# Six packets of constant products put into TensorE's order of a hybrid layer kernel

## The edit

Six tokens `keep` are put into TensorE's table. Each runs 3 to 6 products of a constant 128 by 128 tile with itself (the identity, or the zeroed state where nothing is loaded yet) and writes a bank whose content nobody reads. The letter says which bank: `t` the bank of the transposes, `a` and `d` that of the next event on A or D. The number after it is the count of products. For `t`, TensorE first waits until the transpose before it has been read out. Nothing else in the five tables is moved.

```diff
--- before.py
+++ after.py
@@ -151,18 +151,18 @@
 PE_ORDER = """
...
+    warm p1 keep.t.4.0 p16 turn.0.0 p3 turn.0.1 p5 turn.0.2 p4 turn.0.3 p9 knT.0.0 p1 knT.0.1 p1 knT.0.2 p2 keep.a.6.1 knT.0.3
+    p1 turn.0.4 p1 Dc.0 E.0 p1 G.0 p1 E.1 keep.t.5.2 p1 G.1 turn.0.5 p1 E.2 p1 G.2 p2 E.3 turn.0.6 G.3 p5 turn.0.7 p13 RS.0.0
+    p15 keep.t.3.3 RS.0.1 p10 Z.0.0 Z.1.0 p1 U.0.0 W.0.0 Z.2.0 U.1.0 W.1.0 U.2.0 Z.3.0 W.2.0 Z.0.1 U.3.0 U.0.1 W.3.0 Z.1.1 Z.2.1
...
+    p2 turn.1.2 p3 turn.1.3 p5 Dc.1 E.4 p2 keep.t.4.4 p3 knT.1.0 p1 knT.1.1 p1 knT.1.2 p1 knT.1.3 p1 G.4 turn.1.4 E.5 p1 G.5 p2
...
+    U.7.1 KS.5 vwT p3 V.5 p3 S.5 p4 KS.6 p3 V.6 p2 S.6 p3 KS.7 nkv p2 nqT p3 qT p1 V.7 p1 keep.d.5.5 ncs.0 RqT RS2 ncs.1 qnT p1
...
@@ -241,7 +241,7 @@
         if kind[0] == "p" and kind[1:].isdigit():
             events += [next(todo) for _ in range(int(kind[1:]))]
         else:
-            events.append((kind, *map(int, numbers)))
+            events.append((kind, *(int(n) if n.isdigit() else n for n in numbers)))
     return events
 
 
@@ -284,6 +284,9 @@
 
 
 T_ORDER = [ev for ev in ORDER["pe"] if ev[0] in ON_T]
+TURNS_BEFORE = {ev: sum(e[0] in ON_T for e in ORDER["pe"][:n]) for n, ev in enumerate(ORDER["pe"]) if ev[0] == "keep"}
+NEXT_A, NEXT_D = ({ev: next(e for e in ORDER["pe"][n:] if e[0] in kinds) for n, ev in enumerate(ORDER["pe"]) if ev[:2] == ("keep", which)}
+                  for kinds, which in ((ON_A, "a"), (ON_D, "d")))
 T_FREED = [sum(to_dve(e) == to_dve(ev) for e in T_ORDER[:n + 1]) for n, ev in enumerate(T_ORDER)]
 
 
@@ -787,6 +790,22 @@
                     pe.wait_ge(zeroed, 1)
                     for n in range(WARM_UP):
                         mm(bank_t[:, 0], g_state[:, 0], flat(g_state), start=True, stop=True)
+                elif kind == "keep":
+
+                    n, left = TURNS_BEFORE[ev], ident[:]
+                    if ev[1] == "a":
+                        spare = take_a(NEXT_A[ev])[:, 0:P]
+                    elif ev[1] == "d":
+                        spare = take_d(NEXT_D[ev])[:, 0:P]
+                    else:
+                        spare = bank_t[:, n % NTB, 0:P]
+                        if n >= NTB:
+                            pe.wait_ge(t_free_dve if to_dve(T_ORDER[n - NTB]) else t_free_act, T_FREED[n - NTB])
+                    if n == 0:
+                        pe.wait_ge(zeroed, 1)
+                        left = g_state[:, 0]
+                    for _ in range(ev[2]):
+                        mm(spare, left, left, start=True, stop=True)
                 elif kind == "part":
                     g, j = ev[1:]
                     name, half, what, us = GROUPS[g]
```

More of the change, by code:

```diff
@@ new lines @@
+    p1 turn.0.4 p1 Dc.0 E.0 p1 G.0 p1 E.1 keep.t.5.2 p1 G.1 turn.0.5 p1 E.2 p1 G.2 p2 E.3 turn.0.6 G.3 p5 turn.0.7 p13 RS.0.0
+    p15 keep.t.3.3 RS.0.1 p10 Z.0.0 Z.1.0 p1 U.0.0 W.0.0 Z.2.0 U.1.0 W.1.0 U.2.0 Z.3.0 W.2.0 Z.0.1 U.3.0 U.0.1 W.3.0 Z.1.1 Z.2.1
+    p1 V.0 U.1.1 U.2.1 S.0 Z.3.1 p2 U.3.1 p1 KS.1 p2 V.1 p1 S.1 p2 KS.2 p2 V.2 p1 S.2 p2 KS.3 p2 V.3 p2 S.3 turn.1.0 p1 turn.1.1
+    p2 turn.1.2 p3 turn.1.3 p5 Dc.1 E.4 p2 keep.t.4.4 p3 knT.1.0 p1 knT.1.1 p1 knT.1.2 p1 knT.1.3 p1 G.4 turn.1.4 E.5 p1 G.5 p2
@@ new lines @@
+    E.6 p1 G.6 turn.1.5 p3 E.7 p1 G.7 turn.1.6 E.8 p1 turn.1.7 p1 KS.4 p4 nh.0 p5 nh.1 p7 RS.1.1 RkT.1 p10 RS.1.0 RkT.0 p4 Z.4.0
+    Z.5.0 p1 U.4.0 W.4.0 Z.6.0 U.5.0 W.5.0 Z.7.0 U.6.0 W.6.0 Z.4.1 U.7.0 U.4.1 W.7.0 Z.5.1 Z.6.1 p1 V.4 U.6.1 U.5.1 S.4 Z.7.1 p1
+    U.7.1 KS.5 vwT p3 V.5 p3 S.5 p4 KS.6 p3 V.6 p2 S.6 p3 KS.7 nkv p2 nqT p3 qT p1 V.7 p1 keep.d.5.5 ncs.0 RqT RS2 ncs.1 qnT p1
+    AT RO qdT ncT.0 ncT.1 ns2.0.2 p9 O p3 ns2.0.1 p1 oT.0 p4 ns2.0.0 p1 ns2.1.1 p1 ns2.1.2 npT.0.0 npT.0.1 p1 npT.0.2 npT.1.0 p1
@@ L166 @@
+    ns2.1.0 npT.1.1 npT.1.2 p1 ns2.2.2 no2.0 ns2.2.1 npT.2.0 p1 ns2.2.0 npT.2.1 npT.2.2 noT.0 p1 npT.3.0 npT.3.1 p3 npT.3.2
+    ns2.3.0 npT.4.0 p1 ns2.3.1 npT.4.1 npT.4.2 p1 ns2.3.2 npT.5.0 npT.5.1 p4 npT.5.2 no2.1 npT.6.0 p1 noT.1 npT.6.1 npT.6.2 p2
+    npT.7.0 p1 npT.7.1 p1 oT.1 npT.7.2 no2.2 no2.3 noT.2 p1 noT.3 p3 oT.2 p14 mT.0 p1 mT.1 p7
 """
```

## The program it belongs to

```python
def _layer(x, p_i, w_in, ...):
    h = x @ w_in
    (ra_q, ra_k, ra_v, ra_z, gd_qkv, gd_beta, gd_a, gd_z,
     ns_q, ns_kc, ns_vc, ns_ks, ns_vs, ns_kw, ns_vw, ns_gate, ns_z, merge) = _split(h, IN_SPLITS)
    ret = _retention(ra_q, ra_k, ra_v)
    o_a = _group_norm(ret) * silu(ra_z)
    gq, gk, gv = _split(silu(_causal_conv(gd_qkv, conv_w)), ...)
    gdn = _gated_delta_net(gq, gk, gv, beta, g)
    o_b = _rms_norm(gdn, gdn_norm_w) * silu(gd_z)
    o_c = _nsa(ns_q, ns_kc, ns_vc, ns_ks, ns_vs, ns_kw, ns_vw, ns_gate, ...) * silu(ns_z)
    g_a, g_b, g_c = split(sigmoid(merge), 3)
    mixed = g_a * (o_a @ w_br_a) + g_b * (o_b @ w_br_b) + g_c * (o_c @ w_br_c)
    ple = sigmoid(x @ w_ple_gate) * (p_i @ w_ple)
    return _layer_norm(ALPHA * x + mixed @ w_out + ple, ln_g, ln_b)
```

## The kernel as it stood

| what | value |
| --- | --- |
| time, median of 3 runs | 565.29 us (561.65 to 596.14) |
| the profiled execution | 561.81 us, span 560.0 us |
| spans of the 8 cores | 550.9 to 560.0 us |
| TensorE (PE) busy | 524.6 us, 94% |
| VectorE (DVE) busy | 372.2 us, 66% |
| ScalarE (ACT) busy | 263.1 us, 47% |
| mean granted TensorE clock, by core | 0.979 to 0.989 |
| chain that ended last | PE 61%, DVE 13%, issue 12%, ACT 6%, DMA 6% |

### One profiled run, no edit

How to read it: one execution, slowest core, us unless ns; L and a number is a source line. 1 busy time by engine, 2 the same in 40 slices (tenths; PEclk the granted TensorE clock), 3 DMA queues, 4 the chain that set the end, 5 groups by cost and what they waited for, 6 DMA issues and landing times.

```text
span 560.0 us, 8397 instructions; the slowest of 8 cores (550.9 to 560.0 us)
## 1 busy us (share of the span) xinstructions
PE 524.6 (94%) x3235; PEld 426.6 (76%) x3235; DVE 372.2 (66%) x731; ACT 263.1 (47%) x384; POOL 78.2 (14%) x71
## 2 busy tenths in 40 slices
PE   7999978999899999989999889998799989999994
PEld 4989866989899889768899879996666556777541
DVE  4368789688835456797639964386689756776314
ACT  4554555432523233547622224337445899992110
POOL 2000043224111002214030241001111000000000
PEclk9999989999899999989999999999799999999999
DMA  8672330535642023302554262439359765664970
GB/s 225 186 239 78 113 112 0 132 104 133 217 84 69 3 73 92 99 38 75 132 139 126 76 150 76 151 121 313 135 188 310 259 240 160 235 202 145 300 275 37
DMA packets 47640, 81.80 MB, mean 146 GB/s; under 512 B 26992, under 2 KB 28016, under 8 KB 47216
## 3 DMA queue, kind: packets, MB, share of 16 engines
q1 hardware_dynamic: 47600, 81.26, 47.4%
HBM read 78.10 MB, written 3.15 MB: 145 GB/s over the span
## 4 chain that ended last, share of the span: by engine, by line
PE 61%; DVE 13%; issue 12%; ACT 6%; DMA 6%; SPq 1%; POOL 1%; DVEq 0%; ACTq 0%
PE acc L754 12%; PE acc L756 11%; PE acc L755 11%; PE acc L845 9%; DMA w_raw_sb<-units 2%; DVE w_both_sb L1380 2%; DVE steps_sb L1474 2%; DVE steps_sb L1472 2%; PE bank_t L777 2%; PE bank_d L1059 2%; PE bank_a L1074 2%; PE bank_a L1065 1%; PE bank_d L993 1%; DMA nsa_dram<-stage_sb 1%; DVE mg_sb L1402 1%
## 5 line engine op out<-in xcount | busy, mean ns | idle before, releaser
L1380 DVE TENSOR_TENSOR w_both_sb<-w_raw_sb,w_both_sb 128x1024 fp32r<-128x1024 f32 x72 | 90.5, 1266 | 56.3 <-ACT w_both_sb L1194 55.9
L1194 ACT ACTIVATE w_both_sb<-w_raw_sb 128x1024 fp32r<-128x1024 f32 x72 | 75.5, 1057 | 57.5 <-DMA w_raw_sb<-units 44.4
L754 PE MATMUL acc<-w_both_sb,x_hi_sb 128*128 128x256 f32 (+1 forms) x294 | 92.4, 314 | 3.9 <-DVE w_both_sb L1380 2.5
L754 PE MATMUL acc<-x_hi_sb,w_both_sb 128*128 128x512 f32 (+2 forms) x224 | 90.1, 402 | 5.5 <-DVE w_both_sb L1380 5.5
L756 PE MATMUL acc<-w_both_sb,x_lo_sb 128*128 128x256 f32 (+1 forms) x294 | 87.4, 297 | 0.0
L755 PE MATMUL acc<-w_both_sb,x_hi_sb 128*128 128x256 f32 (+1 forms) x294 | 87.2, 297 | 0.0
L756 PE MATMUL acc<-x_hi_sb,w_both_sb 128*128 128x512 f32 (+2 forms) x224 | 84.4, 377 | 0.0
L755 PE MATMUL acc<-x_lo_sb,w_both_sb 128*128 128x512 f32 (+2 forms) x224 | 84.3, 376 | 0.0
L754 PEld LDWEIGHTS acc<-w_both_sb,x_hi_sb 128*128 128x128 f32 x294 | 56.2, 191 | 9.6 <-DVE w_both_sb L1380 3.8
L755 PEld LDWEIGHTS acc<-w_both_sb,x_hi_sb 128*128 128x128 f32 x294 | 56.2, 191 | 2.9 <-issue 1.7
L756 PEld LDWEIGHTS acc<-w_both_sb,x_lo_sb 128*128 128x128 f32 x294 | 56.1, 191 | 1.7
(11 more groups left out here) (302 smaller groups left out, 946.4 us busy)
## 6 DMA issues: line engine op xcount, KB each, us to landing
w_raw_sb<-units SPq DMA_DIRECT2D x48, 512.0 KB, 5.2
w_raw_sb<-halves SPq DMA_DIRECT2D x42, 512.0 KB, 5.4
x_raw_sb<-halves SPq DMA_DIRECT2D x32, 512.0 KB, 5.9
x_raw_sb<-x_t SPq DMA_DIRECT2D x8, 256.0 KB, 8.6
w_sb<-w SPq DMA_DIRECT2D x2, 1024.0 KB, 7.0
x_raw_sb<-x_t SPq DMA_DIRECT2D x4, 512.0 KB, 5.1
nsa_dram<-stage_sb SPq DMA_DIRECT2D x4, 256.0 KB, 3.7
kv_c_sb<-nsa_dram SPq DMA_DIRECT2D x16, 64.0 KB, 3.4
```

The costliest lines, as they stand in the source:

```text
L754: mm(dst, left_hi, right_hi, start=first, stop=False, skip_group_check=True)
L1194: act.activation(w_h, w_r, ACT.Copy).then_inc(w_hi_done, 1)
L1380: dve.tensor_tensor(w_l, w_r, w_h.bitcast(F32), ALU.subtract).then_inc(w_split, 1)
```

## A guess before measuring

The prediction took TensorE to bound the kernel, busy 94% of the span. A win of 4 us and a loss of 4 us summed to no change: 564.5 us, likely between 559 and 570 us.

## On the chip

Run time went up by 0.69%.

| what | before | after |
| --- | --- | --- |
| time, median | 564.18 us (561.23 to 609.18) | 566.95 us (565.0 to 568.47) |
| ratio to before | | 1.0069, 95% interval 1.0046 to 1.0091 |
| the profiled execution | 561.81 us | 566.26 us, span 564.5 us |
| spans of the 8 cores | 550.9 to 560.0 us | 553.8 to 564.5 us |
| mean granted TensorE clock, by core | 0.979 to 0.989 | 0.975 to 0.992 |

What follows compares the result with a forecast made beforehand.

Steps and rivals of the forecast that it cites:

- TensorE would stand still from E.1 to the end of VectorE's read of turn.0.4: Packet of five before G.1: waits for the one turn bank from about 84.2 to 89.6 us, then 1 us of products.
- the clock may fall: After the long wait before G.1 the TensorE clock may drop too, costing 1.7 us more.
- the drop of the clock near 72 us: Lowered clock there takes 1.7 us; saving it is worth nothing, since TensorE waits for VectorE at 84 us anyway.
- the size of the loss, 4 us: Packet before G.1: loses about 4 us after some is absorbed, though no TensorE wait from 92 to 148 us swallows it.
- 3.2 us for the later turn.0.5: Behind the packet before G.1: turn.0.5 moves from 89.75 to about 93 us.
- the size of the win, 4 us: Packets in existing waits: about 4 of 6.8 us won back, since they fill only part of their waits.
- 6.8 us of lowered clock: Time the lowered clock takes after the waits near 152, 244 and 400 us, leaving out the one near 72 us.
- near 150 us: Wait near 152 us: lowered clock behind it takes 8 x 0.21 = 1.7 us, which a packet can save.
- Near 240 us: Wait near 244 us: lowered clock behind it takes the same 1.7 us, which a packet can save.
- the greatest term, 3.4 us near 400 us: Wait near 400 us: lowered clock behind it takes 12 x 0.28 = 3.4 us, which a packet can save.
- a third to a half: Share of their waits that the packets fill, given as why only about 4 of 6.8 us is won.
- the forecast's way to the slower side, 577 us: Clock falls again despite the packets and the stall before G.1 delays the second half's transfers; slower by over 2%: chance 0.04.

## Review

### Why the prediction missed the loss, though it had the mechanism

**The main cause.** The packet of five products before G.1 writes the only bank of the transposes. TensorE therefore waits there until VectorE has read the transpose turn.0.4 out of it, ahead of one part of the projection and of G.1, which need neither that bank nor that read. With this wait put into the kernel before alone, and no product, TensorE stood still for 4.97 to 4.98 us there on six of the eight cores (2.0 to 2.1 us on the other two), and that kernel had a ratio of 1.0066 (1.0044 to 1.0089) to the one before, against 1.0069 for the whole change. On those two cores the clock had fallen near 81 us, so TensorE came to the wait later. With this packet left out and the other five kept the ratio was 0.9967 (0.9951 to 0.9983), and with its products on a free bank 0.9983 (0.9966 to 1.0).

**Right: where the loss is, and how it comes about.** The forecast said that TensorE would stand still from E.1 to the end of VectorE's read of turn.0.4, then do the products, the part and G.1, and that the clock may fall. The trace after has just that on its slowest core: 4.97 us of waiting, ten records of the packet in 2.15 us, and a granted clock of 0.72 from 90 to 102 us. (The forecast let the standing still begin at 84.2 us; by its own rows E.1 ends at 84.65 us, which makes the 4.95 us to 89.60 us that were then measured as 4.97.) It also gave the drop of the clock near 72 us no worth, and the trace bears that out, though TensorE loses the gain sooner than at the wait near 84 us that was named: on the slowest core after, the packet cut the wait near 72 us to 0.91 us, and the clock held at 1.00 from 74 to 86 us, but TensorE then waited 0.97 us for the decays that VectorE makes and 1.1 us for GpSimd ahead of E.0. On core 3, where that wait ended at 75.7 us before and 75.6 us after, E.0 began at 82.48 us and at 82.40 us; as a mean of the eight cores at 80.5 and 80.8 us.

**Wrong: the size of the loss, 4 us "after some of it is absorbed".** Nothing of it is seen to be absorbed. The forecast had 3.2 us for the later turn.0.5 and 1.7 us for the clock, 4.9 together, and took off about one. Measured as a mean of the eight cores, the stretch from E.0 to turn.0.5 grew by 5.0 us, and the 60 us behind it stayed as they were (60.8 and 60.9 us). TensorE is busy there nearly without a break, as the forecast itself said, up to a wait of 1.3 to 2.3 us for ScalarE just ahead of RS.0.1, and with this packet alone that wait was still 1.3 to 2.1 us. Nor did the rest take it back: with this packet alone turn.0.5 to the end took 465.1 us, before 464.5 us. By the times, the packet costs 1.02% beside the other five (1.0069 less 0.9967), 5.7 us, and 0.69%, 3.9 us, alone. The two don't differ by more than their intervals allow, and they lie on either side of the 4.9 us.

**Wrong: the size of the win, 4 us.** This is the step that most made a loss look like no change. The forecast took about 4 of 6.8 us of lowered clock as won; with the packet before G.1 left out, the five others give 0.33%, 1.9 us (0.9 to 2.8 by the interval). Two faults were in it. First, the terms were read from one core. On the profiled core the clock fell near 150 us, and 1.7 us were put down for it; no other core had that drop before. Near 240 us it fell on four of the eight cores before, and on four after; on each of those four the drop began 4.0 to 4.7 us ahead of the packet, which came too late for it. Secondly, the greatest term, 3.4 us near 400 us, is there on every core, but the packet of five removes it only on some: after, two of eight cores had none, and the mean over the cores went from 4.7 to 3.0 us. On the slowest core, which sets the time, it was 3.4 us before and 5.1 us after. The fault was not that the packets fill too little of their waits: they were taken to fill a third to a half, and on the slowest cores the wait near 72 us went from 2.26 to 0.91 us and that near 394 us from 2.00 to 0.89 us, while the two short waits behind the latter (0.28 and 0.78 us) stayed. Even so the clock fell there on six of eight cores.

**The sum.** In place of -4 + 4 it is about -1.9 + 4.9 = +3.0 us, with a measured +3.9 us (2.6 to 5.1 by the interval). Of the forecast's way to the slower side, 577 us, the first half came, as the clock fell again in spite of the packets; a later delay did not, as the cores took 462.8 us from turn.0.5 to the end, and 464.5 us before. The time, 566.95 us, lies within 559 to 570 us, but the forecast was no change and the change is a loss that its interval sets apart from one.

**Open.** Which of the five packets makes the win isn't settled by times: the one before the compressed scores alone gave 0.9983 (0.9959 to 1.0007), the other four alone 0.9992 (0.9969 to 1.0015). That the former takes off a mean of 1.5 us of lowered clock speaks for it. Nor is it separated how much of the loss before G.1 is the longer wait and how much the clock that falls behind it.

### What to carry to other kernels

Filler work for an idle engine needs a buffer too, and here the wait for that buffer was what it cost: look in the trace up to when the last reader is done with it, and compare that with what ends the idle time now. With one buffer for a kind of work, filler written into it ties every later instruction of the in-order engine to that reader; another buffer made the same products free here. Read a gain that depends on the clock on all the cores, since the clock fell behind the same wait on some and held on others, and if the metric is the slowest core, ask whether that core gets the gain. Take nothing off a loss that lands ahead of a long stretch of unbroken work; here 60 us of it gave nothing back.

### What the runs showed of the hardware

What a fall of the clock takes came in three sizes. Before the last 10 us of a core, each fall took 1.7, 3.4 or 5.1 us by the sum of 1 minus the granted clock, in all eight traces. The Trainium skill, page "TensorE: Matmul & The Clock Gate", section "What's actually happening", has the clock gate at two levels, 1.2 and 2.4 GHz. The rows agree, with 0.50 from 396 to 404 us on one core before and 1.00 on one core after.

The same wait did not always bring the clock down. Before, the wait of 2.15 to 2.17 us for the split weights in front of G.1 was followed by a drop on cores 0, 3 and 4, and by none on cores 2, 5, 6 and 7 (core 1 had no such wait). With nothing but a wait for VectorE's read of the turn bank put in at the same place, a drop followed on all eight cores.

The Trainium skill, page "TensorE: Matmul & The Clock Gate", section "Loop structure matters more than you think", notes beside its good loop that VectorE's copy out of PSUM doesn't break TensorE's warmth, where the next matmuls follow immediately. Here they did not follow immediately: with only a wait for VectorE's read of the turn bank put in, TensorE stood for 4.98 us on the slowest core, and the granted clock over the 4 us around its restart was 0.69.
